# Element-wise work of a delta rule and of an RWKV preparation moved from VectorE to GpSimd

**Profile.** The page is one execution under the profiler, slowest core; times in us unless marked ns, Lnnn a source line. Parts: engine busy times, 40 slices in busy tenths (PEclk is TensorE's granted clock), DMA queues, the critical chain, the costliest instruction groups (busy, mean ns, idle before and its releaser), DMA issues.

```text
span 2796.0 us, 46874 instructions
## 1 busy us (share of the span) xinstructions
PE 2748.7 (98%) x17930; PEld 2380.8 (85%) x17930; DVE 1913.8 (68%) x2378; ACT 1399.0 (50%) x1805; POOL 106.9 (4%) x122
## 2 busy tenths in 40 slices
PE   9999999999999999999999999989999999999998
PEld 8888888888888888888887888788988888888886
DVE  7898887768656556566687665955876566575664
ACT  6545557566434444344567545635664344344444
POOL 0000000151000000000000000030200000000000
PEclk9999999999999999999999999999999999999999
DMA  7555554766666665665465444402645666656654
GB/s 245 184 184 181 158 171 154 231 194 195 190 194 188 192 192 188 195 188 190 150 194 160 128 129 121 147 22 96 198 153 184 198 190 188 195 187 191 192 188 151
DMA packets 415239, 487.83 MB, mean 174 GB/s; under 512 B 14961, under 2 KB 346737, under 8 KB 415073
## 3 DMA queue, kind: packets, MB, share of 16 engines
q1 hardware_dynamic: 413216, 478.55, 54.7%
q0 software_dynamic: 1856, 6.98, 0.7%
HBM read 482.33 MB, written 3.15 MB: 174 GB/s over the span
## 4 chain that ended last, share of the span: by engine, by line
PE 89%; DVE 6%; ACT 3%; issue 2%; DMA 0%; ACTq 0%; SPq 0%; DVEq 0%
PE pg L514 36%; PE pg L521 20%; PE pg L465 17%; PE pg L470 8%; DVE lo L370 1%; PE pg L476 1%; DVE work L924 1%; ACT hi L329 1%; PE p L1687 1%; PE p L1988 1%; DVE xa L782 0%; PE p L2001 0%; DVE dnc L1354 0%; PE p L1243 0%; DVE work L902 0%
## 5 line engine op out<-in xcount | busy, mean ns | idle before, releaser
L370 DVE TENSOR_TENSOR lo<-raw,hi 128x1024 fp32r<-128x1024 f32 x895 | 1081.9, 1228 | 683.9 <-ACT hi L329 680.3
L329 ACT ACTIVATE hi<-raw 128x1024 fp32r<-128x1024 f32 (+1 forms) x894 | 935.6, 1056 | 1118.7 <-PE pg L521 654.3
L514 PE MATMUL pg<-xa,hi 128*128 128x512 f32 x4144 | 1048.1, 395 | 2.4 <-DVE work L417 1.0
L514 PEld LDWEIGHTS pg<-xa,hi 128*128 128x128 f32 x4144 | 745.8, 189 | 140.6 <-issue 2.0
L521 PEld LDWEIGHTS pg<-xa,lo 128*128 128x128 f32 x4208 | 573.3, 190 | 50.0 <-DVE lo L370 10.0
L521 PE MATMUL pg<-xa,lo 128*128 128x256 f32 x4208 | 588.5, 283 | 4.7 <-DVE lo L370 4.7
L465 PE MATMUL pg<-hi,xb 128*128 128x512 f32 x2048 | 506.0, 389 | 0.0
L465 PEld LDWEIGHTS pg<-hi,xb 128*128 128x128 f32 x2048 | 383.9, 188 | 79.4
L470 PE MATMUL pg<-lo,xb 128*128 128x512 f32 x1024 | 273.7, 389 | 0.0
L470 PEld LDWEIGHTS pg<-lo,xb 128*128 128x128 f32 x1024 | 192.2, 188 | 39.9
L514 PE MATMUL pg<-xb,hi 128*128 128x512 f32 x896 | 226.1, 394 | 0.1
(11 more groups left out here) (428 smaller groups left out, 1673.3 us busy)
## 6 DMA issues: line engine op xcount, KB each, us to landing
raw<-w_in SPq DMA_DIRECT2D x264, 512.0 KB, 4.5
raw<-ffn_w SPq DMA_DIRECT2D x256, 512.0 KB, 3.8
raw<-w_up SPq DMA_DIRECT2D x128, 512.0 KB, 3.9
raw<-w_down SPq DMA_DIRECT2D x128, 512.0 KB, 4.5
raw<-w_o SPq DMA_DIRECT2D x32, 512.0 KB, 4.8
raw<-w_out SPq DMA_DIRECT2D x32, 512.0 KB, 4.6
raw<-w_sb_out SPq DMA_DIRECT2D x16, 512.0 KB, 4.9
raw<-w_conv_out SPq DMA_DIRECT2D x16, 512.0 KB, 4.7
```

The lines of the kernel that those rows point to most:

```text
L329: nc.scalar.activation(hi[:, slot, :, 0:g.tiles * P], raw[:, slot, :, 0:g.tiles * P], ACT.Copy).then_inc(hi_ready, 1)
L370: nc.vector.tensor_tensor(lo[:, slot, :, wide_], raw[:, slot, :, wide_], hi[:, slot, :, wide_].bitcast(F32), ALU.subtract).then_inc(lo_rea ...
L514: nc.tensor.matmul(pg[:, par, t, :], lhsT=hi[:, slot, k, c:c + P], rhs=g.x[:, kk, :], start=(j == 0 and k == 0), stop=False)
```

**Starting point.**

| what | value |
|---|---|
| median of 3 runs | 2797.43 us (2796.68 to 2800.03) |
| profiled execution | 2797.85 us, span 2796.0 us |
| PE, PEld busy | 2748.7 us (98%), 2380.8 us (85%) |
| DVE, ACT, POOL busy | 1913.8 us (68%), 1399.0 us (50%), 106.9 us (4%) |
| chain that ended last | PE 89%, DVE 6%, ACT 3%, issue 2% |

**Task.**

```python
def deltanet_group(p, conv_w, a_log, dt_bias, norm_w):
    ...
    qkv = jax.nn.silu(causal_depthwise_conv_2(qkv, conv_w))
    ...
    q = l2norm(q)
    k = l2norm(k)
    beta = jax.nn.sigmoid(gb)
    g = -jnp.exp(a_log) * jax.nn.softplus(ga + dt_bias)
    o = chunked_gated_delta_rule(q, k, v, g, beta)
    o = rmsnorm_2(o, norm_w) * jax.nn.silu(z.reshape(b, s, DN_HEADS, DN_HEAD_DIM))

def chunked_gated_delta_rule(q, k, v, g, beta):
    ...
    q = chunks(q) * (dk ** -0.5)
    ...
    a_strict = jnp.where(strict, jnp.einsum('bhncd,bhnmd->bhncm', kb, k) * decay, 0.0)
    lower = a_strict + jnp.eye(c, dtype=q.dtype)
    ...
    sol = lax.linalg.triangular_solve(lower, rhs, left_side=True, lower=True)
    ...
    qg = q * jnp.exp(gc)[..., None]

def rwkv7_group(p, mu, w0, w2, a0, a2, g2, k_k, k_a, r_k, ln_w, ln_b):
    ...
    kk = kk / jnp.maximum(jnp.sqrt(jnp.sum(kk * kk, axis=-1, keepdims=True)), 1e-12)
    k = pk * (1.0 + (a - 1.0) * k_a)
    ...
    y = wkv7_scan(r_h, heads(decay), k_h, v_h, kk, heads(a))
    ...
    bonus = jnp.sum(r_h * k_h * r_k, axis=-1, keepdims=True) * v_h
```

**Change tried.** GpSimd takes over, in one new sequence before its RWKV rounds (`dn_pool`, then `rwp_pool`): the products with the sigmoid for the column pairs 4 to 11 (`silu_pool`), the scaling of q by its norm for both rounds and of k for the second, the decayed q of both rounds, the masks of levels 1 to 5 of both inversions, and of the preparation kk times a, alpha, rho and the bonus times v. The factor 128 ** -0.5 of q moves into the bias of ScalarE's exponential, which is now two instructions per round instead of one. VectorE keeps the scaling of k in the first round, the first mask and the rest. Some waits move: the transposes of v and the inversion's start on VectorE wait for GpSimd's products, and beta waits for GpSimd's kk times a.

```diff
@@ -1195,9 +1195,8 @@
         inv_pe = [x + s_ for l in range(LEVELS) for x in ([f"t{l}", f"u{l}"] if l else ["t0"]) for s_ in "ab"]
-        inv_dve = ["m0a", "m0b", "m1a", "u0a", "m1b", "u0b"]
-        for l in range(1, LEVELS):
-            inv_dve += ([f"m{l + 1}a", f"m{l + 1}b"] if l + 2 < LEVELS else []) + [f"u{l}a", f"u{l}b"]
+        inv_dve = ["m0a", "m0b", "x0"] + [f"u{l}{s_}" for l in range(LEVELS) for s_ in "ab"]
+        inv_pool = [f"m{l}{s_}" for l in range(1, LEVELS - 1) for s_ in "ab"]
         inv_act = [f"t{l}{s_}" for l in range(1, LEVELS) for s_ in "ab"] + ["xt"]
@@ -1230,7 +1229,7 @@
                     if l < last:
-                        S.dve.wait(pe, f"m{l}{s_}", r)
+                        (S.pool if l else S.dve).wait(pe, f"m{l}{s_}", r)
                     if l:
@@ -1294,16 +1293,14 @@
                                               nm[0][h].rearrange("p (n m) c -> p n m c", n=2), ALU.subtract)
-            dve_link(ins)
+            S.dve.done(ins, "x0", r)
+            S.dve.wait(dve, "x0", r)
...
                     S.pe.wait(dve, f"t{l}{s_}", r)
-                    if l + 1 < last:
-                        S.dve.done(nc.vector.tensor_tensor(nm[0][:, four], n_[:, four, LOW], mask(l + 1), ALU.mult),
-                                   f"m{l + 1}{s_}", r)
                     if not l:
@@ -1321,6 +1318,12 @@
+        def mask_pool(pool, S, r, l, n_, nm):
+            S.dve.wait(pool, "x0", r)
+            for s_, (n, four) in FOUR.items():
+                S.pe.wait(pool, f"t{l - 1}{s_}", r)
+                S.pool.done(nc.gpsimd.tensor_tensor(nm[0][:, four], n_[:, four, LOW], mask(l), ALU.mult), f"m{l}{s_}", r)
+
         class Trio:
@@ -1342,6 +1345,14 @@
             nc.vector.tensor_tensor(work[:, pair, PAD:COLS], work[:, pair, PAD:COLS],
+                                    dnc[:, conv_at(m):conv_at(m) + 2], ALU.mult).then_inc(dn_silu, 1)
+
+        def silu_pool(pool, m):
+
+            pair = slice(2 * m, 2 * m + 2)
+            pool.wait_ge(dn_sig, m + 1)
+            pool.wait_ge(dn_silu, m)
+            nc.gpsimd.tensor_tensor(work[:, pair, PAD:COLS], work[:, pair, PAD:COLS],
                                     dnc[:, conv_at(m):conv_at(m) + 2], ALU.mult).then_inc(dn_silu, 1)
@@ -1392,8 +1403,6 @@
-            if 1 <= v <= 8:
-                silu_dve(dve, 3 + v)
             if v < 8:
@@ -1412,7 +1421,8 @@
-        L2 = Trio("l2", ["sum"], ["done"], ["sq0", "sq1", "ln", "root"])
+        L2 = Trio("l2", ["sum"], ["k"], ["sq0", "sq1", "ln", "root"], ["q"])
+        L2K = Steps(sem("l2_k1"), ["k"])
         GT = Trio("gates2", ["t", "gc"], ["dt", "soft", "g", "t", "gc", "nbeg"], ["beta", "ln", "ea", "eg"])
@@ -1434,20 +1444,33 @@
             if b:
-                L2.dve.wait(act, "done", b - 1)
+                L2.dve.wait(act, "k", b - 1)
+                L2.pool.wait(act, "q", b - 1)
             L2.act.done(nc.scalar.activation(l2_rn, all4, ACT.Ln, bias=EPS), "ln", b)
...
             L2.act.wait(act, "ln", b)
-            L2.act.done(nc.scalar.activation(l2_rn, l2_rn, ACT.Exp, scale=-0.5), "root", b)
-
-        def l2_scale(dve, b):
-            L2.act.wait(dve, "root", b)
-            dve.wait_ge(dn_silu, 2 * b + 6)
-            q, k = (work[:, t + 4 * b:t + 4 * b + 4, PAD:COLS] for t in (DQ, DK))
-            nc.vector.scalar_tensor_tensor(out=q, in0=q, scalar=128 ** -0.5, in1=l2_rn[:, 0:8:2],
-                                           op0=ALU.mult, op1=ALU.mult)
-            L2.dve.done(nc.vector.tensor_tensor(k, k, l2_rn[:, 1:8:2], ALU.mult), "done", b)
+            q, k = l2_rn[:, 0:8:2], l2_rn[:, 1:8:2]
+            nc.scalar.activation(q, q, ACT.Exp, scale=-0.5, bias=float(-0.5 * np.log(128.0)))
+            L2.act.done(nc.scalar.activation(k, k, ACT.Exp, scale=-0.5), "root", b)
+
+        def l2_scale_k_dve(dve):
+            L2.act.wait(dve, "root", 0)
+            dve.wait_ge(dn_silu, 6)
+            k = work[:, DK:DK + 4, PAD:COLS]
+            L2.dve.done(nc.vector.tensor_tensor(k, k, l2_rn[:, 1:8:2], ALU.mult), "k", 0)
+
+        def l2_scale_q_pool(pool, b):
+            L2.act.wait(pool, "root", b)
+            pool.wait_ge(dn_silu, 2 * b + 6)
+            q = work[:, DQ + 4 * b:DQ + 4 * b + 4, PAD:COLS]
+            L2.pool.done(nc.gpsimd.tensor_tensor(q, q, l2_rn[:, 0:8:2], ALU.mult), "q", b)
+
+        def l2_scale_k_pool(pool):
+            L2.act.wait(pool, "root", 1)
+            pool.wait_ge(dn_silu, 8)
+            k = work[:, DK + 4:DK + 8, PAD:COLS]
+            L2K.done(nc.gpsimd.tensor_tensor(k, k, l2_rn[:, 1:8:2], ALU.mult), "k")
@@ -1493,7 +1516,7 @@
             yield from skip(10)
-            l2_scale(dve, 0)
+            l2_scale_k_dve(dve)
             yield from skip(4)
@@ -1520,8 +1543,8 @@
                   ["row", "kk", "kq", "v", "k"] + inv_pe + ["v0", "s1", "m1", "v1", "o"],
-                  ["mask", "n", "n2", "attn", "qg"] + inv_dve + ["rhs1", "o"],
-                  ["min", "e", "eq", "v", "k"] + inv_act + ["v0", "s1", "v1"])
+                  ["mask", "n", "n2", "attn"] + inv_dve + ["rhs1", "o"],
+                  ["min", "e", "eq", "v", "k"] + inv_act + ["v0", "s1", "v1"], ["qg"] + inv_pool)
         quad = lambda n: p4[:, n:n + 2, :].rearrange("p a (b c) -> p (a b) c", b=4)
@@ -1544,7 +1567,9 @@
             if not r:
-                L2.dve.wait(pe, "done", 0)
+                L2.dve.wait(pe, "k", 0)
+            else:
+                L2K.wait(pe, "k")
             DN.act.wait(pe, "eq", r)
@@ -1552,6 +1577,7 @@
             DN.dve.wait(pe, "n", r)
+            L2.pool.wait(pe, "q", r)
             for n, (hh, c) in enumerate(units):
@@ -1590,6 +1616,7 @@
             DN.act.wait(pe, "v1", r)
+            DN.pool.wait(pe, "qg", r)
             for hh in range(4):
@@ -1651,17 +1678,14 @@
             yield
-            DN.act.wait(dve, "eq", r)
-            q1 = work[:, DQ + H:DQ + H + 4, PAD + P:COLS]
-            DN.dve.done(nc.vector.tensor_tensor(q1, q1, dn_eq[:, :, :], ALU.mult), "qg", r)
-            yield
-            DN.dve.wait(dve, "qg", r)
+            yield
+            DN.dve.wait(dve, "n2", r)
+            dve.wait_ge(dn_silu, 10)
+            DN.pool.wait(dve, "qg", r)
             inverse_m0_dve(DN, r, dn_n, [dn_nm])
...
             yield
-            for i, _ in enumerate(inverse_dve(dve, DN, r, dn_n, [dn_nm], dn_xx, dn_xt)):
-                if i == 5 and not r:
-                    l2_scale(dve, 1)
+            for _ in inverse_dve(dve, DN, r, dn_n, [dn_nm], dn_xx, dn_xt):
                 yield
@@ -1679,6 +1703,33 @@
+        def decayed_q_pool(pool, r):
+            H = 4 * r
+            DN.act.wait(pool, "eq", r)
+            DN.pe.wait(pool, "kq", r)
+            L2.pool.wait(pool, "q", r)
+            q1 = work[:, DQ + H:DQ + H + 4, PAD + P:COLS]
+            DN.pool.done(nc.gpsimd.tensor_tensor(q1, q1, dn_eq[:, :, :], ALU.mult), "qg", r)
+
+        def dn_pool(pool):
+            for m in range(4, 8):
+                silu_pool(pool, m)
+            l2_scale_q_pool(pool, 0)
+            silu_pool(pool, 8)
+            decayed_q_pool(pool, 0)
+            silu_pool(pool, 9)
+            for l in range(1, LEVELS - 1):
+                mask_pool(pool, DN, 0, l, dn_n, [dn_nm])
+                if l == 2:
+                    silu_pool(pool, 10)
+                if l == 4:
+                    silu_pool(pool, 11)
+                    l2_scale_k_pool(pool)
+            l2_scale_q_pool(pool, 1)
+            decayed_q_pool(pool, 1)
+            for l in range(1, LEVELS - 1):
+                mask_pool(pool, DN, 1, l, dn_n, [dn_nm])
+
         DF = Trio("dnf", ["sum"], ["o1", "o2", "lo"], ["sq", "ln", "root", "hi"])
@@ -1740,9 +1791,9 @@
         RP = Trio("rwp", ["wa0", "wa1", "kk", "bonus", "bt", "vt01", "vt23", "b2"],
-                  ["scan0", "scan1", "sc", "k", "kk", "ba", "alpha", "beta", "bonus", "kappa", "rho", "bn", "bn3"],
+                  ["scan0", "scan1", "sc", "k", "kk", "beta", "bonus", "kappa", "bn3"],
                   ["tanh", "wa0", "wa1", "kkr", "sq", "kf", "max", "ln", "root", "em", "ep", "bonus", "bt", "kt", "vt01",
-                   "vt23", "b2", "k2"])
+                   "vt23", "b2", "k2"], ["ba", "alpha", "rho", "bn"])
         lora_in = sem("lora_in")
@@ -1818,6 +1869,7 @@
             RP.act.wait(pe, "kt")
+            RP.pool.wait(pe, "rho")
             mat(pe, "ba", 0)
@@ -1901,12 +1953,9 @@
             yield
-            RP.dve.wait(dve, "kk")
-            RP.dve.done(nc.vector.tensor_tensor(rw_a[:, :, :], rw_a[:, :, :], rw_kk[:, :, :], ALU.mult), "ba")
-            yield
-            RP.act.wait(dve, "ep")
-            RP.dve.wait(dve, "ba")
-            RP.dve.done(nc.vector.tensor_tensor(jc(rw_ar[:, 0]), jc(rw_kk[:, :, :]), ctok(rw_ep, 0), ALU.mult), "alpha")
+            yield
+            RP.pool.wait(dve, "ba")
+            RP.act.wait(dve, "em")
             yield
@@ -1917,15 +1966,13 @@
             yield
+            RP.act.wait(dve, "ep")
```

(23 more changed lines are left out.)

**Predicted.** TensorE bounds the kernel, so only its idle gaps can yield gain: preparation 2 saved, 1 lost; delta rule 1.5 saved, 1 lost; about 0.5 later. Net 2 us at best of 2797.4, 1 taken: 2796.5 us, between 2791 and 2803.

**Outcome.** New time over old: 1.0039, so close to no change.

The kernel is slower. With the change the median of 6 runs is 2807.58 us (2805.84 to 2811.11), beside 2797.73 us for the kernel before (2796.68 to 2800.03). The ratio computed over the single runs is 1.0039, with a 95% interval from 1.0029 to 1.0049; the quotient of the medians is 1.0035. The time lies outside the predicted range of 2791 to 2803.

The account below looks back on a forecast made before the run.

Parts of the forecast that it names:

- That VectorE gets back only part of its share: Wherever GpSimd works beside VectorE: a third or more of GpSimd's time comes back as slower VectorE work.
- The preparation: 2 us of 3.75 of TensorE's idle time saved, 1 lost to a wait: RWKV preparation, 1780 to 1810 us: relieving VectorE saves about 2 us of TensorE's 3.75 idle; waiting for GpSimd loses 1.
- VectorE standing still for kk times a, 2 us: Preparation: GpSimd ends kk times a at about 1787.5; VectorE, weight slabs queued behind that wait, stands still some 2 us.
- The delta rule: 1.5 saved, 1 lost: Inversion's start: about 1.5 us saved where VectorE held TensorE; 1 lost as silu 9 comes later, ahead of v's transposes.
- The strongest way to the other side, 2805: Both stages: GpSimd's in-order queue delays silu 9 and masks, slows VectorE, weight blocks late; costs about 8 us; slower: 0.15.

**Why the prediction was wrong.**

The prediction was 2796.5 us, a gain of about 1; the kernel took 2807.6 us, 9.85 more than before. The main cause: in the RWKV preparation, where VectorE is the limit, each GpSimd instruction that reads SBUF stops a VectorE instruction with two SBUF inputs until it ends. In three places the stop was 3.40, 3.25 and 3.95 us, 10.6 us in sum, where 4.6 us of work had been taken off VectorE. With only the preparation's four products moved the kernel took 2807.7 us beside 2797.3; with only the delta rule's part moved 2799.4, not distinguishable from before (between 0.8 us below and 4.5 above).

- **That VectorE gets back only part of its share, a third or more of GpSimd's time being lost as slower VectorE work.** This was the step that failed, in its mechanism and its size. The prediction read an operation that took 1.12 us instead of 0.69 beside a GpSimd mask as a loss of speed. The runs fit a wait for the rest of that mask, which itself takes 0.73 us in the median. The same wait behind an instruction of 128x2048 is nearly as long as that instruction: a subtraction of 1.22 us took 4.62. In the 30 us of the preparation that hold the three stops, GpSimd was busy for 15.65 us, and the 10.6 us of the stops are two thirds of that, where the prediction had a third or more. A run settled it: the kernel before, with GpSimd multiplying constants at the same four points and nobody waiting for it, took 2808.4 us beside 2797.3. VectorE instructions of 1.22 and of 2.29 us both grew by 1.69 us there, and one that reads PSUM kept its 0.68. With memsets instead, which read nothing, it took 2797.7 and no VectorE instruction grew. The Trainium skill, "SBUF — State Buffer", section "Who interferes with whom", states that a VectorE instruction with two SBUF inputs contends with a GpSimd instruction that reads SBUF, not with one that only writes it. The same section of the Trainium skill calls this contention an exclusive lock. This case's traces agree with both. That GpSimd waits in its turn fits them but is not shown, as no run has its products of 128x2048 alone: its first began at 1782.32, inside a subtraction of VectorE that ran until 1783.37, and took 5.56 us.
- **The preparation: 2 us of 3.75 of TensorE's idle time saved, 1 lost to a wait.** It lost 9.1: TensorE began the matmuls that sum the bonus 9.8 us late, less the 0.7 that were there at the start. Up to VectorE's eight bonus products, from which these sums are made, two operations of 2.29 us had left VectorE, 4.6 us, against stops of 10.6 and one more idle us. That makes about 7 us, and with the 0.7 from ahead of the stage it comes near the 8.0 by which the bonus products were late on VectorE (ready at 1806.90 instead of 1798.94).
- **TensorE's clock, which the prediction left out.** TensorE stood still for 3.36 and 5.19 us in one piece, and after each stop eight matmuls took about 3.6 us instead of 2.0, near the lower of its two levels (1.2 against 2.4 GHz). The first such group cost nothing further, as TensorE then waited for VectorE anyway. After the second a pair of groups took 2.07 and 3.62 us instead of 1.22 and 2.00, 2.5 us more, while a wait of 0.48 us that stood at this place before fell away. With these some 2 us, the 8.0 on VectorE become the 9.8 at the bonus sums.
- **VectorE standing still for kk times a, 2 us.** GpSimd ended at 1787.88, near the estimate of 1787.5, but no idle time shows: VectorE was stopped within its own subtraction until 1788.97. The stop hid the wait. At its usual length the subtraction would have ended at 1785.57, and VectorE, which needs the result before it goes on, would have waited up to 2.3 us. So up to 2.3 of the first stop's 3.40 us would have been lost without any stop, as the prediction had it; the two other stops have no such wait behind them. With the products issued in pieces the subtraction was held for 0.2 us only, and the wait showed: 4.12 us idle, 2.0 of them because GpSimd was slower (7.52 us instead of 5.56); the kernel took 2807.3 us.
- **The delta rule: 1.5 saved, 1 lost.** Neither showed. Some 18 us left VectorE there, its busy time fell by 9.8 us only, and TensorE's busy time from 1440 to 1780 us is 329.2 against 328.8. A mask cost GpSimd 1.15 us in the mean, where the prediction took 0.81. The same stops are seen there (an operation of 0.69 us took 1.76 beside a product of GpSimd with the sigmoid), but VectorE idles for up to 4.6 us at a time in this stage and takes them up. TensorE's transposes of v, which the product of column pair 9 with the sigmoid (silu 9) was to delay, did not wait.
- **The strongest way to the other side, 2805: late weight blocks, because silu 9 and the masks are held back and VectorE is slowed.** It was right in its direction and near in size, and it named the slowed VectorE and the late weights. Silu 9 did not delay TensorE, and all or nearly all of the loss lay in the preparation. With 0.15 for slower it was given too small a chance.

**What to carry to other kernels.**

Before moving element-wise work from VectorE to GpSimd, ask not how busy VectorE is but what it does beside: where its instructions have two SBUF inputs, the moved one can stop it for most of GpSimd's duration (here 3.3 to 4.0 us behind a product of 128x2048) in place of its own 2.3. In this case the move could be borne only where VectorE had idle time, and there it gained nothing, as TensorE was busy for 329 of 340 us before and after. When a row shows a slowed instruction, compare its end with the end of the other engine's instruction before calling it a share of bandwidth.

**What the runs showed of the hardware.**

- Beside a GpSimd product of 128x2048 that reads SBUF, a VectorE instruction of 1.22 us with two SBUF inputs took 4.62 us, one of 0.69 took 3.94, and one of eight bonus products took 4.43, the others 0.47 to 0.48. One with a PSUM and an SBUF input kept its 0.68.
- Copies with one SBUF input were held too: 64x64 took 0.67 to 0.71 us each beside GpSimd products in pieces of 128x256, and 0.18 to 0.19 without them.
- GpSimd takes 5.0 to 5.6 us for a float32 product of 128x2048, waiting included, and about 0.53 us for a memset of 128x512. The memsets did not disturb VectorE at all.
- GpSimd in pieces is slower: eight pieces of 128x256 took 7.5 to 9.5 us where one instruction of 128x2048 took 5.0 to 5.6. Part of this is a price per piece, as the shortest piece of kk times a took 0.73 us, 5.9 for eight; that the rest is waiting for VectorE is likely, but was not measured.
- TensorE, at full clock for the whole stage before, fell to about half speed after standing still for 3.36 us and again after 5.19 us; the granted clock of the 30 us from 1780 on was 0.89 instead of 1.00.
